# Down projections in seven-product blocks over all 22 k-tiles, one product at a time, with sums made by adding transfers

## The chip, the cores and the metric

One core of a Trainium2 chip runs the whole program. The metric is the device time of one execution in microseconds; the kernel before takes 2032.39 us (median of 3 runs, 2032.06 to 2033.12).

## The reference

Two layers (d_model 1024, d_ff 2816) of an encoder on 512 prompt and 64 sample frames. Each layer runs a half-step feed-forward, a mixing part, and a second half-step feed-forward; the feed-forward's last product, `@ wd`, is what changes.

```python
def ffn_half(x, g, wg, wu, wd):
    h = rmsnorm(x, g)
    return x + 0.5 * ((jax.nn.silu(h @ wg) * (h @ wu)) @ wd)

def layer(h, pos, cache, n1, w1g, w1u, w1d, nm, w_in, ..., w_out, n2, w2g, w2u, w2d):
    h = ffn_half(h, n1, w1g, w1u, w1d)
    z = rmsnorm(h, nm) @ w_in
    m, st = token_mix(z, pos, ...)
    h = h + m @ w_out
    h = ffn_half(h, n2, w2g, w2u, w2d)
    return h, st
```

`wd` has 2816 rows (22 k-tiles of 128) and 1024 columns (8 output tiles of 128). All 576 frames (tokens) are worked on together, in two halves of 288 columns. A final rmsnorm gives the outputs.

## The kernel before, in words

Everything is in float32, done as fp32r pairs: ACT copies an operand to its high part, DVE or POOL subtracts that from the operand for the low part, and a product of two operands takes three matmuls (high by high, high by low, low by high). A matmul here is a 128x128 weight tile by 288 columns.

The program has four feed-forward phases (two per layer), each a gate/up part (PE at L1515, in blocks of seven products in place of eight) and then a **down phase**, which is the change's subject. In it PE works on four pairs of output tiles:

- 14 k-tiles of every output go plainly: `product` (L1455 to L1464), 6 matmuls for one k-tile of one output, over slots of 7 tiles (448 KB) that SP loads (L700 to L727).
- 8 k-tiles (numbers 7 to 14) go in seven-product blocks for a pair of outputs: `block_set` (matmul at L1687), 84 matmuls each, weights from `down_raw` (1024 KB a pair).

The order is written out by hand for every engine: two outputs' first slots, `plain(2)`, then for g in 0 to 3 `block_set(g)` and `plain(g+3)`. The last output goes by halves of tokens in the last phase (`plain_by_halves`, L1655), with `early_tokens` between: square sums (L1921) and transposes (L1916) of tokens that are finished. A phase has 8 x 84 plain and 4 x 84 block matmuls, 1008.

Beside it ACT makes high parts (`high` L936, blocks L1083 and L1094); DVE makes low parts (L2344, L2109, L2078), the sums of weights (`down_combine`, L2060 to L2068) and of hidden tiles (`block_sum`), and adds outputs into the residual `h` as each pair is done (`add_down` L2001 and L2007, `block_third` L2044 and L2050). As outputs arrive, ACT and DVE turn them into the next part's operand (`absorb` L954, `absorb_low` L1981) and sum squares (`square_in_turn` L949, `add_square` L1987). POOL does nothing in a down phase; its first work after it is the low part of the mixing weights (L879), from ACT's high part (L936, slot ZIN), which ACT makes in `down_to_mixing` after output 5. The first mixing product, "z:k", needs that slot, and outputs 0 to 5 at its start.

Of the kernel before, what the change touches and what calls it, by code (L numbers as in the profile page):

```python
# [58 lines left out]
DOWN_SLOTS = 2 * KD  # L59
F1D = 0  # L60
ZIN = F1D + DOWN_SLOTS
AB = ZIN + len(WIN)
CC = AB + 6
F2D = CC + 2
SLOTS = F2D + DOWN_SLOTS
KEY_SLOT = ZIN + WIN.index("kpe")
assert all(x % RING == 0 for x in (F1D, ZIN, AB, F2D, SLOTS))
# [9 lines left out]
DOWN_ORDER = [16, 17, 18, 19] + list(range(7)) + [20, 21, 15]  # L77
DOWN_K = 7
NP = len(DOWN_ORDER)
BLOCK_K = 7  # L80
EVEN_K, ODD_K = slice(BLOCK_K, BLOCK_K + KD, 2), slice(BLOCK_K + 1, BLOCK_K + KD, 2)
X_PAIR = [0, 1, 2, 3, 2, 3, 2, 3]
SUMS_AT = [(3, 0), (3, 0), (3, 0), (1, 0), (1, 1)]
DOWN_PAIR = [0, 1, 3, 2, 2, 2, 2, 3]
H_PARTS = 8


def down_first(n):

    return (15, 15, 0, 0)[n] if n < 4 else (0, 15)[n % 2]  # L90


def down_tile_of(n):

    return n % 2 if n < 4 else n // 2


def down_unit(g, j):

    return ((0 if g % 2 else 4) + j) % 8  # L100


def down_set(ph, g):

    return 4 * ph + g
# [34 lines left out]
def slot_size(s):  # L140

    if F1D <= s < ZIN or F2D <= s < SLOTS:
        return DOWN_K * P
# [5 lines left out]
def raw_from(s):  # L149

    return P if F1D <= s < ZIN or F2D <= s < SLOTS else 0
# [227 lines left out]
def build(nc, a, outs):  # L379
    ctx = ExitStack()  # L380
    with ctx:
# [61 lines left out]
        fh = at("hidden_high", [P, KF, NT], F32R, act0 + KF * U)  # L443
        fl = at("hidden_low", [P, KF, NT], F32R, act0)
# [8 lines left out]
        b12 = at("b12", [P, KP, 2, HALF], F32R, act0 + 9 * U)  # L453
# [6 lines left out]
        td = at("down_parts", [P, 4, 2, 3, HALF], F32R, x0)  # L460
        tdf = at("down_full", [P, 4, 2, 3, HALF], F32, x0)
        down_raw = at("down_raw", [P, 4, 2, 2 * P], F32, x0 + 4 * 2 * 3 * HALF * 4)
        down_acc = at("down_sums", [P, 5, HALF], F32, x0 + 4 * 2 * 3 * HALF * 4 + 4 * 2 * 2 * P * 4)
# [73 lines left out]
        g_rows = at("gain_rows", [LATE_ROW + N_GAINS - EARLY_ROWS, P], F32, act0 + 14 * U)  # L537
        y_tok = at("y_tok", [P, 5, D_MODEL], F32, act0)
# [41 lines left out]
        fh_ready, f_ready = sem("hidden_high_ready"), sem("hidden_ready")  # L580
# [7 lines left out]
        y_ready, out_scaled = sem("y_ready"), sem("out_scaled")  # L588
        y_left, y_right = sem("y_left"), sem("y_right")
        last_half, last_h = sem("last_tile_half"), sem("last_h_half")  # L590
        down_in = sem("down_in")
        d_high, d_sum, d_used = sem("down_chunk_high"), sem("down_chunk_sum"), sem("down_chunk_used")
        d_low = sem("down_chunk_low")
        d_left, d_out, d_scaled, h_part = sem("down_left"), sem("down_out"), sem("down_scaled"), sem("h_part")
        dt_sum, dt_high, dt_ready = sem("down_t_sum"), sem("down_t_high"), sem("down_t_ready")
        h_by_act, plain_low = sem("h_by_act"), sem("plain_low")

# [33 lines left out]
        def _(sp):  # L631
# [29 lines left out]
            def gate_up(layer, w, w_up, w_gate):  # L661
# [6 lines left out]
                sp.wait_ge(low_ready, layer * SLOTS + ((F1D, F2D)[w] + RAW))  # L668
# [6 lines left out]
                else:  # L675
                    if w == 0:
                        sp.wait_ge(h_part, H_PARTS * (2 * layer))
                        stand_alone(sp)
                    load(0, 0)
                if w == 0:  # L680
                    sp.wait_ge(slot_used, layer * SLOTS + RING)
                    if layer == 0:
                        sp.wait_ge(x_in[3], 16)
# [16 lines left out]
            def down(layer, base_slot, w, phase):  # L700

                def plain(n):
                    k0, m = down_first(n), down_tile_of(n)
                    src = w[layer, k0 * P:(k0 + DOWN_K) * P, m * P:(m + 1) * P].rearrange("(k p) n -> p k n", p=P)
                    into(base_slot + n, layer, 0, [(tiles(base_slot + n, DOWN_K, 1), src)])

                def block_set(g):
                    d = down_set(phase, g)
                    if g == 0:
                        sp.wait_ge(prod_ready, (phase + 1) * KF)  # L710
                    else:
                        sp.wait_ge(d_low, 7 * d)
                    stand_alone(sp)
                    src = w[layer, BLOCK_K * P:(BLOCK_K + KD) * P, 2 * g * P:2 * (g + 1) * P].rearrange("(k p) n -> p k n", p=P)
                    sp.dma_start(down_raw[:, :, :, :].rearrange("p q e c -> p (q e) c"), src).then_inc(down_in, 16)

                for n in range(4):
                    plain(n)
                block_set(0)
                plain(4)  # L720
                plain(5)
                for g in range(4):
                    plain(2 * g + 6)
                    plain(2 * g + 7)
                    if g < 3:
                        block_set(g + 1)
                plain(14)  # L727
                plain(15)

            def w_in(layer, zs_):  # L730
                src = a["w_in"][layer].rearrange("(k p) n -> p k n", p=P)
                if zs_[0] == WIN[0]:
                    sp.wait_ge(h_part, H_PARTS * (2 * layer + 1))
                    stand_alone(sp)
# [24 lines left out]
            def mix_loads(layer):  # L759

                sp.wait_ge(slot_used, layer * SLOTS + (RING + ZIN))
# [84 lines left out]
            for layer in range(DEPTH):  # L846
                gate_up(layer, 0, a["w1_up"], a["w1_gate"])
                down(layer, F1D, a["w1_down"], 2 * layer)
                feed_mixing(layer)
                gate_up(layer, 1, a["w2_up"], a["w2_gate"])  # L850
                down(layer, F2D, a["w2_down"], 2 * layer + 1)
# [11 lines left out]
        def _(pool):  # L863
            pool.sem_inc(low_ready, RAW)
            low_of = lambda s, n: dict(out=wl[s % RING][:, 0:n], in0=raw[s % RAW][:, raw_from(s):raw_from(s) + n],
# [42 lines left out]
            def ffn(layer, w, d):  # L908
# [5 lines left out]
                pool.wait_ge(low_ready, layer * SLOTS + (d + RAW + DOWN_SLOTS))  # L914

            for layer in range(DEPTH):
                ffn(layer, 0, F1D)
                for s in range(ZIN, F2D):
                    low(layer, s, 0)
                ffn(layer, 1, F2D)  # L920
# [3 lines left out]
        def _(act):  # L924
            def high(layer, s, ahead=0):
# [3 lines left out]
                act.wait_ge(slot_used, layer * SLOTS + ahead + (s + 1))  # L929
                n = slot_size(s % SLOTS)  # L930
# [5 lines left out]
                nc.scalar.activation(wh[s % RING][:, 0:n], raw[s % RAW][:, raw_from(s):raw_from(s) + n], ACT.Copy).then_inc(high_ready, 1)  # L936
# [63 lines left out]
            def gate_up(layer, w, base_slot, slot_free):  # L1000
# [8 lines left out]
                def during(i, b):  # L1009
# [12 lines left out]
                    if last:  # L1022
                        for k in DOWN_ORDER[:4]:
                            split_hidden(ph, k)
                            if k == 17:
                                done(A12)
                                high(layer, base_slot)
                        done(S2)
                        high(layer, base_slot + 1)
# [423 lines left out]
        def _(pe):  # L1453
# [494 lines left out]
            for m in range(KD - 1):  # L1948
                y_chunk(2, m)
# [860 lines left out]
```

## Time and profile before

| what | value |
| --- | --- |
| median of 3 runs | 2032.39 us |
| span of the profiled execution | 2030.9 us |
| PE busy | 2015.1 us (99%) |
| DVE busy | 1669.0 us (82%) |
| ACT busy | 973.4 us (48%) |
| POOL busy | 356.0 us (18%) |
| moved by DMA | 175.39 MB, mean 86 GB/s |
| the four down phases | start at 272.21, 885.26, 1270.88 and 1883.90 us |

The profile is of one execution, whose span is 1.5 us under the median of the runs. The busy time of an engine is a sum over parts of the program with different limits; which engine holds the end in a part is read from the chain of waits, followed back from the last instruction.

### The profile page before, as it was taken

To read this page: it belongs to the slowest core of one execution; us is meant where nothing else is said; L and a number is where in the kernel's file an instruction comes from. 1 tells how busy PE (TensorE), PEld (TensorE's weight loads), DVE (VectorE), ACT (ScalarE), POOL (GpSimd) and SP (SyncE) were. 2 spreads that over 40 slices of the span, in tenths; PEclk is the share of its full clock that TensorE was granted. 3 is DMA by queue.
4 is the path that set the end of the run, shared out by engine and by line. 5 is a ranking of instruction groups with operands and counts; after the bars stand their busy time and mean duration, and the time that the engine had idled before them with its cause. 6 is when DMAs were issued, how large, how long until landed. Compare 5 with 4: busy or idle time off the path is not lost.

```text
span 2030.9 us, 40762 instructions
## 1 busy us (share of the span) xinstructions
PE 2015.1 (99%) x15326; PEld 1962.2 (97%) x15326; DVE 1669.0 (82%) x2459; ACT 973.4 (48%) x1772; POOL 356.0 (18%) x218
## 2 busy tenths in 40 slices
PE   9999999999999999999999999999999999999998
PEld 8999999999879999999999999999987899999998
DVE  7999998755667999998689999976467599999975
ACT  6544453354646444453364444434546464444533
POOL 1222200032111222200012222001321213222000
PEclk9999999999999999999999999999999999999999
DMA  4323232342122232322223322324221123232331
GB/s 135 104 83 103 84 93 85 88 111 67 35 55 84 84 103 83 103 86 86 79 85 103 103 83 82 113 79 114 74 69 45 50 76 104 85 101 80 95 98 66
DMA packets 235894, 175.39 MB, mean 86 GB/s; under 512 B 35200, under 2 KB 232064, under 8 KB 235776
## 3 DMA queue, kind: packets, MB, share of 16 engines
q1 hardware_dynamic: 233664, 171.68, 28.4%
q10 hardware_dynamic: 2112, 2.10, 0.3%
q8 instruction: 79, 1.29, 0.3%
q14 instruction: 39, 0.32, 0.1%
HBM read 170.14 MB, written 3.62 MB: 86 GB/s over the span
## 4 chain that ended last, share of the span: by engine, by line
PE 92%; DVE 4%; ACT 2%; issue 1%; DMA 0%; DVEq 0%; SPq 0%
PE pair L1515 43%; PE pair L1464 32%; PE pair L1687 9%; PE pair L1837 1%; PE pair L1557 1%; DVE t_parts L2187 1%; PE pair L1817 1%; PE pair L1828 1%; PE pair L1823 1%; PE pair L1860 1%; PE pair L1845 1%; PE pair L1655 1%; ACT square L943 1%; DVE t_parts L2470 0%; DMA x_tok<-in_x_sample_dram 0%
## 5 line engine op out<-in xcount | busy, mean ns | idle before, releaser
L1515 PE MATMUL pair<-t_parts,chunk_high 128*128 128x288 f32 x4480 | 893.7, 295 | 2.3 <-issue 1.7
L1515 PEld LDWEIGHTS pair<-t_parts,chunk_high 128*128 128x128 f32 x4480 | 718.7, 188 | 3.8 <-DVE chunk_low L2152 3.8
L1515 PE MATMUL pair<-t_parts,chunk_low 128*128 128x288 f32 x2240 | 661.1, 295 | 0.0
L1515 PEld LDWEIGHTS pair<-t_parts,chunk_low 128*128 128x128 f32 x2240 | 420.9, 188 | 0.0
L988 ACT ACTIVATE chunk_high<-chunk_sum 128x512 fp32r<-128x512 f32 x320 | 199.4, 631 | 380.2 <-DVE chunk_sum L2140 184.7
L885 POOL TENSOR_TENSOR chunk_low<-set_raw,chunk_high 128x512 fp32r<-128x512 f32 x160 | 229.9, 1446 | 719.0 <-ACT chunk_high L988 719.0
L879 POOL TENSOR_TENSOR w_low<-raw,w_high 128x1024 fp32r<-128x1024 f32 (+1 forms) x46 | 113.0, 2459 | 590.4 <-ACT w_high L936 590.4
L2152 DVE TENSOR_TENSOR chunk_low<-chunk_sum,chunk_high 128x512 fp32r<-128x512 f32 x320 | 207.1, 689 | 8.1 <-ACT chunk_high L988 0.5
L1464 PE MATMUL pair<-hidden_high,w_high 128*128 128x288 f32 x868 | 186.1, 296 | 0.0
L1464 PE MATMUL pair<-hidden_high,w_low 128*128 128x288 f32 x868 | 185.9, 296 | 0.0
L1464 PE MATMUL pair<-hidden_low,w_high 128*128 128x288 f32 x868 | 185.6, 295 | 0.0
L936 ACT ACTIVATE w_high<-raw 128x896 fp32r<-128x896 f32 (+2 forms) x110 | 108.7, 990 | 96.3 <-PE pair L1687 53.4
L988 ACT ACTIVATE chunk_high<-set_raw 128x512 fp32r<-128x512 f32 x240 | 145.7, 620 | 0.0
L1464 PEld LDWEIGHTS pair<-hidden_low,w_high 128*128 128x128 f32 x868 | 140.0, 189 | 0.0
L1464 PEld LDWEIGHTS pair<-hidden_high,w_high 128*128 128x128 f32 x868 | 139.7, 189 | 0.0
L1464 PEld LDWEIGHTS pair<-hidden_high,w_low 128*128 128x128 f32 x868 | 139.7, 189 | 0.0
L1464 PE MATMUL pair<-x_high,w_high 128*128 128x288 f32 x448 | 97.9, 300 | 0.0
L1464 PE MATMUL pair<-x_high,w_low 128*128 128x288 f32 x448 | 95.9, 296 | 0.0
L1464 PE MATMUL pair<-x_low,w_high 128*128 128x288 f32 x448 | 95.8, 295 | 0.0
L1007 ACT ACTIVATE outputs<-outputs 128x576 f32<-128x576 f32 x88 | 59.1, 686 | 75.3 <-DVE outputs L2221 75.3
L1094 ACT ACTIVATE chunk_high<-chunk_sum 128x512 fp32r<-128x512 f32 x64 | 39.1, 633 | 112.9 <-DVE chunk_sum L2060 96.1
L2135 DVE TENSOR_TENSOR chunk_sum<-set_raw 128x512 f32<-128x512 f32 x80 | 80.3, 1003 | 11.8 <-PE pair L1515 11.8
(312 smaller groups left out, 3833.5 us busy)
## 6 DMA issues: line engine op xcount, KB each, us to landing
set_raw<-in_w_gate_dram SPq DMA_DIRECT2D x44, 1024.0 KB, 5.3
set_raw<-in_w_up_dram SPq DMA_DIRECT2D x43, 1024.0 KB, 5.3
raw<-in_w_down_dram SPq DMA_DIRECT2D x64, 448.0 KB, 3.6
down_raw<-in_w_down_dram SPq DMA_DIRECT2D x16, 1024.0 KB, 5.1
raw<-in_w_in_dram SPq DMA_DIRECT2D x20, 512.0 KB, 3.9
raw<-in_w_in_dram SPq DMA_DIRECT2D x16, 256.0 KB, 3.9
raw<-in_w_out_dram SPq DMA_DIRECT2D x8, 512.0 KB, 3.4
raw<-in_w_out_dram SPq DMA_DIRECT2D x16, 256.0 KB, 3.9
```

The costliest lines, as they stand in the source:

```text
L879: nc.gpsimd.tensor_tensor(**low_of(s, slot_size(s))).then_inc(low_ready, 1)
L885: nc.gpsimd.tensor_tensor(out=cl[:, j], in0=set_raw[b][:, :, int(j == A12), 0:P], in1=ch[:, j].bitcast(F32), op=ALU.subtract).then_inc(low ...
L936: nc.scalar.activation(wh[s % RING][:, 0:n], raw[s % RAW][:, raw_from(s):raw_from(s) + n], ACT.Copy).then_inc(high_ready, 1)
L943: nc.scalar.activation(squares[m][:, :], h[:, m, :], ACT.Square).then_inc(sq_made, 1)
L988: nc.scalar.activation(ch[:, j], src, ACT.Copy).then_inc(chunk_high, 1)
L1007: nc.scalar.activation(g, g, ACT.Silu).then_inc(silu_done, 1)
L1094: nc.scalar.activation(ch[:, down_unit(g, j)], src, ACT.Copy).then_inc(d_high, 1)
L1464: mm = nc.tensor.matmul(ps[p][:, half, 0:HALF], w, x[:, half * HALF:(half + 1) * HALF], start=first and k == 0 and q == 0, stop=last and k ...
L1515: mm = nc.tensor.matmul(out, c[:, j, p, :], tr[p // 2][:, seat(p), x, t, :], start=p == 0 and n == 0, stop=p == KP - 1 and n == 2)
L1687: mm = nc.tensor.matmul(out, c[:, down_unit(g, j), p, :], block_part(t, p, x), start=p == 0 and k == 0, stop=p == KP - 1 and k == 2)
L2135: ins = nc.vector.tensor_tensor(cf[:, S1], block(b, 0, 1), block(b, 1, 1), ALU.add)
L2152: nc.vector.tensor_tensor(cl[:, j], src, ch[:, j].bitcast(F32), ALU.subtract).then_inc(low_by_dve, 1)
```

## The change

All 22 k-tiles now go in seven-product blocks: 11 pairs of k-tiles (k and k+11), outputs 0 to 3 against 4 to 7, tokens 0 to 287 against 288 to 575. A phase runs the seven products one after the other as **stages** M2, M1, M7, M6, M5, M3, M4, each for all of its four output tiles: 11 rows x 4 tiles x 3 matmuls = 132. A stage has three groups of rows (4, 4 and 3 rows, 1024, 1024 and 768 KB of weights), a group two **units** (a pair of output tiles each), so that a phase has 42 units, whose high and low parts stand in a ring of 4 buffers. M4 goes tile by tile, each over its three groups, and `tile_out_of` follows every tile.

- **Weights.** SP loads M2's, M1's, M5's and M4's blocks (buffers `down_weights` and `down_block`). POOL then makes the sums for M7, M6 and M3 in `down_block` one after the other, and those for M5 in three `down_weights` buffers, by transfers with an addition (`accum_op`), straight from the weights in HBM: 12 in a phase. The weights are read twice from HBM.
- **Hidden tiles.** DVE makes T3, T2 and T1 in place (`part_sum`); T4 is made by three adding transfers within SBUF.
- **Outputs.** ACT copies the sums of M2, M1, M7 and M6's first products out of PSUM (`keep_product`); DVE and six more adding transfers within SBUF (C11, C21, C22, and each of them into `h`) combine them. The first four outputs' other half is done in `pair_out`, when M3 ends, the last four's in `tile_out_of`.
- **The ends.** In the last phase `early_tokens` stands before M4's last tile and the squares begin with the outputs. ACT's high part of mixing's first slot stands after output 6 and the square of output 3.
- The buffers and slots of the old blocks go, and SP's loads of `w_in` wait for a unit of the down phase.

The core of the diff (POOL's part, PE's, and ACT's and DVE's where the prediction speaks of them):

```diff
+M2, M1, M7, M6, M5, M3, M4 = range(STAGES)
+GROUP_K = [4, 4, 3]
+IN_Z = (M1, M7, M6, M3)
+COPIED_AT = (5, 6, 11, 12, 17, 17, 18, 18)
...
+def ring_of(u):
+    return (u if u < TURN_AT else u + 2) % RING
...
+            def add_to(dst, k0, rows, cols, signal):
+                    src = weights[layer, k0 * P:(k0 + rows) * P, cols].rearrange("(k p) n -> p k n", p=P)
+                    stand_alone(pool)
+                    nc.gpsimd.dma_start(dst, src, accum_op=ALU.add).then_inc(signal, 16)
...
+                add_to_block(M7, KH, second)
+                for n in (12, 13, 14):
...
+                    add_to(wd[b][:, 0:rows, :], 4 * (n % GROUPS), rows, second, wd_added[n % GROUPS])
+                add_to_block(M6, 0, second, [0])
+                pool.wait_ge(m_copied, len(COPIED_AT) * ph + 4)
+                add_part(acc11, acc_u, c11_added)
+                add_to_block(M6, 0, second, [1, 2])
...
-                        if m in (5, 6):
-                            high(layer, ZIN + m - 5)
-                down(layer, 0, F1D, tail)
+                    absorb(m, count, layer * KD + G_MIX)
+                    if m == 0:
+                        down_square(layer, 0, 0)
+                    elif m > 3:
+                        down_square(layer, 0, m - 3)
+                    if m == 6:
+                        high(layer, ZIN)
...
+                for n in range(GROUPS * M4):
+                    stage, g = group_of(n)
+                    pe.wait_ge(x_low, N_GROUPS * ph + n + 1)
+                    for pp in range(2):
+                        u = 2 * n + pp
+                        if g == 0:
+                            room(stage, pp)
+                        lows_made(pe, ph, u + 1)
+                        for pl in range(2):
+                            mm = tile_of_unit(u, pl)
+                        mm.then_inc(w_used, 1)
+                for pp in range(2):
+                    room(M4, pp)
+                    for pl in range(2):
+                        for g in range(GROUPS):
+                            u = 2 * GROUPS * M4 + GROUPS * pp + g
...
+                        if pl == 0:
+                            mm.then_inc(tile_done, 1)
+                            if pp and between is not None:
+                                between()
...
+            def pair_out(ph, pp):
+                part = acc_u[:, 2 * pp:2 * pp + 2, :]
+                used_units(dve, ph, 2 * GROUPS * M3 + 5 + pp)
+                dve.wait_ge(c22_added, 32 * ph + 16)
+                nc.vector.tensor_tensor(part, halves(2 + pp), part, ALU.add).then_inc(m_sum, 1)
...
+                part_low(ph, 19)
+                unit_low(ph, 37)
+                part_low(ph, 20)
+                pair_out(ph, 0)
+                unit_low(ph, 38)
+                pair_out(ph, 1)
+                unit_low(ph, 39)
...
+                lows(0)
+                lows(1)
+                tile_out_of(ph, 0)
+                square_of(0)
+                unit_low(ph, 40)
+                lows(2)
+                unit_low(ph, 41)
+                lows(3)
+                tile_out_of(ph, 1)
+                lows(4)
+                square_of(1)
+                tile_out_of(ph, 2)
+                lows(5)
+                square_of(2)
+                lows(6)
+                square_of(3)
+                tile_out_of(ph, 3)
+                lows(7)
...
+                    for m in range(4):
+                        if m == 2:
+                            tile_out_of(ph, 0)
+                            unit_low(ph, 40)
+                            unit_low(ph, 41)
+                        dve.wait_ge(h_ready, count + m + 1)
+                        y_part(m, slice(0, NT))
+                        square_part(m, m, slice(0, NT))
+                    tile_out_of(ph, 1)
+                    for m in range(4, KD):
+                        dve.wait_ge(c22_added, 32 * (ph + 1))
+                        y_part(m, EARLY)
+                        if m < KD - 1:
+                            square_part(m, m, EARLY)
```

POOL, from the end of a gate/up part through the start of the down phase. Before, the low part of mixing's first slot comes next:

```order
L885 TENSOR_TENSOR chunk_low<-set_raw_74,chunk_high 128x512 [waits chunk_high]
L884 REGISTER_ALU
L885 TENSOR_TENSOR chunk_low<-set_raw_74,chunk_high 128x512 [waits chunk_high]
L911 REGISTER_ALU
L911 COMPARE_AND_BRANCH
L879 TENSOR_TENSOR w_low_55<-raw_49,w_high_51 128x1024 [waits high_ready,low_ready]
```

Now (`down_c_88` is the buffer of C11, `down_u` that of the kept products):

```order
L1008 DMA down_block<-in_w_down_dram 128x4x512 [waits down_block_in0,down_low]
L1008 DMA down_block<-in_w_down_dram 128x4x512 [waits down_block_in1,down_low]
L1008 DMA down_block<-in_w_down_dram 128x3x512 [waits down_block_in2,down_low]
L1008 DMA down_weights_79<-in_w_down_dram 128x4x512 [waits down_weights_in0]
L1008 DMA down_weights_80<-in_w_down_dram 128x4x512 [waits down_weights_in1]
L1008 DMA down_weights_81<-in_w_down_dram 128x3x512 [waits down_weights_in2]
L1008 DMA down_block<-in_w_down_dram 128x4x512 [waits down_block_added0,down_low]
L1012 DMA down_c_88<-down_u 128x1152 [waits product_copied]
L1008 DMA down_block<-in_w_down_dram 128x4x512 [waits down_block_added1,down_low]
L1008 DMA down_block<-in_w_down_dram 128x3x512 [waits down_block_added2,down_low]
```

The low part moves behind 21 transfers, and M6's second and third groups (the last two rows) stand behind M7's, M5's and C11's.

ACT, from the last weights of the first layer's first down phase into mixing. Before:

```order
L936 ACTIVATE w_high_53<-raw_49 128x896 [waits slot_used,raw_loaded0,down_chunk_used]
L936 ACTIVATE w_high_54<-raw_50 128x896 [waits slot_used,raw_loaded1,down_chunk_used]
L954 ACTIVATE x_high<-h,gains 128x576 [waits h_ready] x5
L949 ACTIVATE sq_tmp<-h 128x576 [waits h_ready,sq_added]
L954 ACTIVATE x_high<-h,gains 128x576 [waits h_ready]
L949 ACTIVATE sq_tmp<-h 128x576 [waits h_ready,sq_added]
L936 ACTIVATE w_high_51<-raw_49 128x1024 [waits slot_used,raw_loaded0]
```

Now:

```order
L1224 ACTIVATE w_high_54<-down_weights_83 128x768 [waits down_weights_in4,down_used]
L1096 ACTIVATE x_high<-h,gains 128x576 [waits h_ready] x3
L1091 ACTIVATE sq_tmp<-h 128x576 [waits h_ready,sq_added]
L1096 ACTIVATE x_high<-h,gains 128x576 [waits h_ready]
L1091 ACTIVATE sq_tmp<-h 128x576 [waits h_ready,sq_added]
L1096 ACTIVATE x_high<-h,gains 128x576 [waits h_ready]
L1091 ACTIVATE sq_tmp<-h 128x576 [waits h_ready,sq_added]
L1078 ACTIVATE w_high_51<-raw_49 128x1024 [waits down_used,slot_used,raw_loaded0]
```

The high part of mixing's slot (the last row of both) stood after outputs 0 to 5 and two squares; it stands now after outputs 0 to 6 and four squares (the first of them ahead of these rows).

DVE, where M3 ends and M4 starts, now (`down_u` in these rows is `pair_out`, `hidden_parts` M4's operand, `w_low` the units 36 to 39):

```order
L2125 TENSOR_TENSOR w_low_57<-down_weights_82,w_high_53 128x1024 [waits down_high]
L2119 TENSOR_TENSOR hidden_parts<-hidden,hidden_parts 128x4x288 [waits down_x_high]
L2125 TENSOR_TENSOR w_low_58<-down_weights_80,w_high_54 128x1024 [waits down_high]
L2119 TENSOR_TENSOR hidden_parts<-hidden,hidden_parts 128x3x288 [waits down_x_high]
L2146 TENSOR_TENSOR down_u<-pair,down_u 128x576 [waits c22_added,down_used]
L2148 SCALAR_TENSOR_TENSOR down_u<-down_u,rms 128x576 [waits down_sum]
L2152 TENSOR_TENSOR h<-down_u,h 128x2x288 [waits c11_added,down_sum]
L2125 TENSOR_TENSOR w_low_55<-down_weights_83,w_high_51 128x768 [waits down_high]
L2146 TENSOR_TENSOR down_u<-pair,down_u 128x576 [waits c22_added,down_used]
```

Unit 38's low part (the row of 768) stands behind the three operations of the first `pair_out`. Before, DVE made the last slots' low parts (L2344) right behind the last block's outputs (L2044, L2050), while PE had a whole plain output of 84 matmuls to work on.

## Rows read from the trace of the kernel before

**Rows 1.** The page: busy time by engine, granted clock in slices, chain by engine.
```profile
PE 2015.1 (99%) x15326; PEld 1962.2 (97%) x15326; DVE 1669.0 (82%) x2459; ACT 973.4 (48%) x1772; POOL 356.0 (18%) x218
...
PEclk9999999999999999999999999999999999999999
...
PE 92%; DVE 4%; ACT 2%; issue 1%; DMA 0%; DVEq 0%; SPq 0%
```
**Rows 2.** Chain of waits, second down phase; columns: start us, us, what.
```profile
885.26 33.60 PE pair L1464 x252
918.86 11.14 PE pair L1687 x84
...
997.03 22.39 PE pair L1464 x168
1019.42 12.89 PE pair L1557 x96
```
**Rows 3.** Busy time in that phase: us, PE, PEld, DVE, ACT, POOL, clock, DMA, GB/s.
```profile
885.30:1019.40 134.10, 134.10 (x1010) 134.10 (x1009) 105.18 (x141) 53.41 (x77) 2.40 (x1) 1.00 0.28 85
```
**Rows 4.** Groups of instructions by shape: busy us, mean ns of one, idle before.
```profile
L2050 DVE TENSOR_TENSOR h<-down_sums,h 128x576 f32<-128x576 f32 x32 | 22.7, 751 | 0.0
...
L1987 DVE TENSOR_TENSOR sq_sum<-sq_sum,sq_tmp 128x576 f32<-128x576 f32 x23 | 17.3, 753 | 0.9 <-ACT sq_tmp L949 0.7
...
L1191 ACT ACTIVATE chunk_high<-set_raw 128x1024 fp32r<-128x1024 f32 x16 | 16.8, 1047 | 7.7 <-PE pair L1464 4.5 <-issue 3.0 <-DMA set_raw<-in_w_up_dram 0.2
...
L949 ACT ACTIVATE sq_tmp<-h 128x576 f32<-128x576 f32 x23 | 15.4, 672 | 11.5 <-issue 7.8 <-DVE h L2007 3.7
...
L2465 DVE TENSOR_TENSOR chunk_low<-set_raw,chunk_high 128x1024 fp32r<-128x1024 f32 x12 | 14.7, 1221 | 1.9 <-ACT chunk_high L1191 1.9
...
L954 ACT ACTIVATE x_high<-h,gains 128x576 fp32r<-128x576 f32 x16 | 11.5, 766 | 20.1 <-DVE h L2007 20.1
...
L2109 DVE TENSOR_TENSOR hidden_low<-hidden,hidden_high 128x1152 fp32r<-128x1152 f32 x8 | 10.8, 1356 | 0.4
...
L1083 ACT ACTIVATE hidden_high<-hidden 128x1152 fp32r<-128x1152 f32 x8 | 9.2, 1152 | 0.0
...
L2032 DVE TENSOR_TENSOR down_sums<-pair,down_sums 128x288 f32<-128x288 f32 x16 | 7.3, 458 | 0.6
```
**Rows 5.** DVE's timeline in the first down phase: start us, us, what.
```profile
384.84 1.43 DVE L2044 SCALAR_TENSOR_TENSOR down_sums<-down_sums,rms 128x576 f32<-128x576 f32 x2
...
389.52 3.73 DVE L1981 SCALAR_TENSOR_TENSOR x_low<-h,gains,x_high 128x576 fp32r<-128x576 f32 x5
```
**Rows 6.** From the first down phase into mixing: the chain, ACT's and POOL's timelines.
```profile
384.01 28.79 PE pair L1464 x216
...
394.63 1.05 ACT L936 ACTIVATE w_high<-raw 128x1024 fp32r<-128x1024 f32 x1
...
395.82 2.40 POOL L879 TENSOR_TENSOR w_low<-raw,w_high 128x1024 fp32r<-128x1024 f32 x1 [138.11 <-ACT w_high L936]
```
**Rows 7.** Chain of waits, end of the run.
```profile
2006.86 8.33 PE pair L1655 x63
2015.20 0.79 PE pair L1921 x8
2015.98 1.80 PE pair L1916 x16
2017.79 2.80 PE pair L1655 x21
2020.59 0.77 PE pair L1916 x7
```
**Rows 8.** DMA queue (packets, MB, share of 16 engines) and an issue (KB, us to landing).
```profile
q1 hardware_dynamic: 233664, 171.68, 28.4%
...
down_raw<-in_w_down_dram SPq DMA_DIRECT2D x16, 1024.0 KB, 5.1
```

More of the change, by code:

```diff
@@ new lines, in ring_part, with hidden_part, parts_of @@
+        def ring_part(ring, u):
+            rows = GROUP_K[group_of(unit_group(u)[0])[1]]
+            return ring[ring_of(u)][:, 0:rows * 2 * P].rearrange("p (k c) -> p k c", k=rows)
+        def hidden_part(n):
+            stage, g = group_of(n)
+            k0 = (0 if stage in (M2, M3, M4) else KH) + 4 * g
+            return slice(k0, k0 + GROUP_K[g]), EARLY if stage in (M7, M5, M3) else LATE
+        def parts_of(n):
+            stage, g = group_of(n)
+            if stage == M4:
+                return [hr[:, 4 * g:4 * g + GROUP_K[g], cols] for cols in (EARLY, LATE)]
+            return [operand[x_buffer(n)][:, x, 0:GROUP_K[g], :] for x in range(2)]
@@ L698, in gate_up @@
                 stand_alone(sp)
[L700 to L712, printed above, removed]
-                    stand_alone(sp)
[L714 to L728, printed above, removed]
@@ L916, in _ @@
             for layer in range(DEPTH):
-                ffn(layer, 0, F1D)
-                for s in range(ZIN, F2D):
+                ffn(layer, 0)
+                down(layer, 0, a["w1_down"])
+                for s in range(SLOTS):
                     low(layer, s, 0)
-                ffn(layer, 1, F2D)
+                ffn(layer, 1)
+                down(layer, 1, a["w2_down"])
         @block.scalar
@@ new lines, in down_to_mixing @@
+                down(layer, 0)
+                for m in range(KD):
+                    if m == 2:
+                        unit_high(ph, 40)
+                        unit_high(ph, 41)
+                    absorb(m, count, layer * KD + G_MIX)
[5 more added lines that the diff above has]
+                        high(layer, ZIN)
+                    if m == 7:
+                        high(layer, ZIN + 1)
@@ new lines, in tile_of_unit @@
+                def tile_of_unit(u, pl):
+                    n, pp = unit_group(u)
+                    stage, g = group_of(n)
+                    out = ps[pp + 2 * (stage % 2)][:, pl, 0:HALF]
+                    xs, r = parts_of(n), ring_of(u)
+                    for k in range(GROUP_K[g]):
+                        c = slice((2 * k + pl) * P, (2 * k + pl + 1) * P)
+                        for i, (wt, x) in enumerate(((wh[r][:, c], xs[0]), (wh[r][:, c], xs[1]), (wl[r][:, c], xs[0]))):
+                            mm = nc.tensor.matmul(out, wt, x[:, k, :], start=g == 0 and k == 0 and i == 0,
+                                                  stop=g == GROUPS - 1 and k == GROUP_K[g] - 1 and i == 2)
+                    return mm
@@ L1941, in _ @@
                 gate_up(layer, 0, updates(layer, -1))
[L1942 removed]
+                down(layer, 0)
                 mixing(layer)
@@ new lines, in lows, with square_of @@
+                def lows(m):
+                    absorb_low(m, count + m, layer * KD + m, layer * KD + G_MIX + m)
+                def square_of(m):
+                    add_square(count + m, 2 * KD * layer + m)
+                down(ph)
+                lows(0)
[7 more added lines that the diff above has]
+                tile_out_of(ph, 1)
```

951 lines of the change are left out of this document (445 added, 506 removed).

## The prediction

> **What bounds the kernel now.** I read the page first: PE is busy 99% of the span, its clock is full in every slice, and the chain that ended last is PE for 92% [rows 1]. Only PE's own instructions, or new waits of PE, can then move the time. Second, the chain within a down phase: the pieces follow one another without a gap from 885.26 to 1019.42 us, 134.16 us for 1008 matmuls, 133.1 ns each, plain and block pieces alike [rows 2]. Third, the engines in that phase: DVE is busy 105 of 134 us, ACT 53, POOL 2.4, and DMA 28% at 85 GB/s [rows 3]. DVE is the engine with the least room; POOL and DMA have most. Last, the ends of the phases: into mixing PE runs on without a wait [rows 6], and so it does into the early tokens at the end of the run [rows 7]. All sums below are against the profiled span, 2030.9 us; the median is 1.5 us above it.
>
> **1. Fewer products.** Seven stages of 132 matmuls are 924 in place of 1008. 84 x 133.1 ns = 11.2 us a phase, **-44.7 us** in four. A stage is 132 x 133.1 ns = 17.57 us, a phase 123.0.
>
> **2. DVE and ACT between the ends.** A stage needs four weight units of 1024 and two of 768, and operand parts of 1152, 1152 and 864. ACT: 4 x 1.05 + 2 x 0.79 + 2 x 1.15 + 0.86 = 8.9 us; DVE: 4 x 1.22 + 2 x 0.92 + 2 x 1.36 + 1.02 = 10.5 us [rows 4], the 768 and 864 scaled from the wider ones. Both are under 17.57, so they are hidden by PE. With the in-place sums (9 of some 1.2 us), the pair sums, scalings and outputs (4 x 0.75, 3 x 1.5, 6 x 0.75, 8 x 0.46), DVE has some 99 of 123 us. It costs nothing on average; where its list comes in a heap, it does.
>
> **3. The start of M4.** Call T0 the end of M3. In a list where nothing waits DVE takes 0.71 us for 576 columns and 0.75 for a low part of `x` [rows 5]. The ring frees unit 38's buffer only 2.4 us before T0 (18 matmuls), ACT then makes its high part, and DVE's list to its low part is part 19, unit 37, part 20, three operations of `pair_out(0)`, unit 38. Part 20 ends near T0 + 0.85, the three at 2.95, unit 38 at 3.9. PE wants it at T0 + 3.2, after 24 matmuls: 0.8 us late with the hop, in four phases +3.2. From there the list is `pair_out(1)` 6.0, unit 39 7.2. Then in the phases before mixing two lows, tile 0, a square and unit 40: 7.2 + 1.5 + 0.9 + 0.7 + 1.2 = 11.5; PE wants it at 8.8 + 0.8 + 1.6 = 11.2. Late 0.3, twice 0.6. Before gate/up the list is 0.5 longer than PE's need, in the last phase 0.9 (four operations of 0.71, a tile, unit 40). Together **+5.2 us**.
>
> **4. Into mixing.** Before, ACT made the slot's high part at 394.63 and POOL its low part by 398.2, 8 us before the phase ended at 406.40 (384.01 plus 168 matmuls) [rows 6]; nothing waited. Now the high part stands behind output 6 and square 3, and those wait for DVE. From unit 40 at 11.5: low 12.2, unit 41 13.1, low 13.9, tile 1 14.8, low 15.5, square 16.3, tile 2 17.2, low 17.9, square 18.7. ACT's square 3 then takes 0.67, the high part 1.05, POOL 0.14 + 2.40: 23.0. M4 ends at 17.57 + 1.1 = 18.7. PE waits 4.3 us, twice: **+8.6 us**.
>
> **5. The last phase.** The early tokens come before the last tile, at 13.2 + 0.8 + 0.9 = T0 + 14.9. The squares and gains they need begin only with the outputs: unit 41 13.0, four operations 15.9, tile 1 16.8, six of 288 columns 19.3 at 0.42. PE waits 4.4 us: **+4.4 us**. Before, the pieces joined [rows 7]. The work after the last matmul, 10.3 us from 2020.59 to the end, I leave as it is: one tile's square, gain and transposes stay in both.
>
> **6. The adding transfers.** No row of before has one, so I bound them. The nearest row is the plain load of the same 1024 KB, 5.1 us to landing; all loads of the queue moved 171.68 MB in 28.4% of 2030.9 us, 298 GB/s while they ran, 3.52 us for 1024 KB [rows 8]. What decides is M6's weights: they need M7's sums first, and POOL's queue puts M5's three adds, and for the second group C11's, ahead of them. From the phase's start, 7.25 groups of plain loads (M1, M2's rest, M5, M4's first) take 25.5 us. Ahead of M6's first group landing are 6.5 groups of adds, ahead of its second 8.06. They are due 3 x 17.57 - 1.05 - 1.22 = 50.4 us, and 6.4 later, 56.8. At the load's price they land at 25.5 + 22.9 + 1.5 = 49.9 and 25.5 + 28.4 + 1.5 = 55.4, just in time (1.5 is the landing's part of 5.1 beyond 3.5): 0 is the lower end. At 1.1 times that, the first is 1.8 us late, **+7.2 us** in four phases; I take this, near the only row there is, with a little for the second operand that an addition has to read. At 1.5 times, the second is 12.8 late, +51; at twice, 26.9, +108. Those are the upper ends. POOL issues in order: while it waits for C11's copy, M6's rest waits too, but that copy is made at 38.5 us, before the queue of bytes is through.
>
> The Trainium skill (DMA: Bandwidth & Descriptors, "Anatomy of one DMA — SWDGE (gpsimd) path") gives a transfer issued by GpSimd about 2.0 us and its bytes over 436 GB/s. An estimate from that is 4.4 us for 1024 KB, of which 2.4 are movement; by it the adds are in time, this term is 0 and the sum 7.2 lower. It does not speak of additions, and no run here shows one.
>
> **Sum.** -44.7 + 5.2 + 8.6 + 4.4 + 7.2 = -19.3; span 2011.6, median **2013 us**. The gain is gone when the adds make each phase 6.6 us late (26.4 over four): 25.5 + 28.4r + 1.5 = 56.8 + 6.6, r = 1.28, a group in 4.5 us.
>
> **Rivals.**
> *A, the ends don't wait.* DVE's list at M4 is shorter than I count, and the adds are hidden: -44.7 and a few us, 1988 to 2000. For it: rows of DVE overlap by some hundredths. Against: the order puts ACT's high part behind output 6 whatever DVE's pace. 0.10.
> *B, the adds take about 1.5 times a load (slower).* The place is ACT's unit 18 and 20, the first of M6, waiting for `down_block`. -44.7 + 18.2 + 51.2 = +24.7, about 2057, from 2030 to 2064; it decides from 4.5 us a group on. For it: the margin at the load's price is only 0.5 us. Against: DMA is 28% busy in this phase [rows 3]. 0.22.
> *C, adds at half a load's rate (slower).* Each element is read twice, once from HBM and once from its destination, over the same engines. -44.7 + 18.2 + 107.6 = +81, about 2113. 0.14: no row excludes it. The Trainium skill (Collectives: The Full Stack, "The bandwidth ceiling: the fold count and why AG ≠ RS ≠ AR") says that a reducing transfer ran at half the copy's rate as its two source reads share one ring. That was between cores, and nothing here shows it.
> *D, other waits eat the gain.* POOL issues late, as M5's adds and C11's copy hold up M6's in its order, or PE's `room` waits for sums at each stage; 3 to 8 us a phase more: 2025 to 2040. The change then does not do what it says. 0.12.
>
> **How the numbers follow.** My forecast has 0.42, its own range 2000 to 2024. The range 1995 to 2062 takes the forecast, D, nearly all of B and half of A; it leaves C and the other half of A out. About 0.2% (4 us) is what a measurement of this kernel tells from no change, 2028.3 to 2036.5. Faster: forecast 0.42, A 0.10, a third of D 0.04, so 0.56. Same: half of D and a little of B, 0.08. Slower: most of B 0.20, C 0.14, the rest of D 0.02, so 0.36.
>
> **What would show it.** Right: 924 matmuls in a phase's chain at about 133 ns; in M1 to M5 no wait of PE longer than 2 us; a wait of about 4 us before "z:k" ended by POOL's low part; about 1 us at M4's start ended by DVE; about 4 before the early tokens. Landing of a 1024 KB add in 5 to 6 us. Wrong: PE waiting for units 18 or 20 by many microseconds, with the add to `down_block` as what released ACT (B, C); a phase of 123 us with no waits at its end (A); POOL's issues late with the DMA queue empty (D).

## The result: slower, 2065.87 us against 2032.62

| | median us | runs | ratio to before, 95% interval |
| --- | --- | --- | --- |
| before | 2032.62 (2032.06 to 2033.12) | 4 | |
| the change | 2065.87 (2065.63 to 2066.64) | 4 | 1.0165 [1.0151, 1.0179] |

The forecast was 2013 us, the range 1995 to 2062; the time lies 3.9 us above the range. The profiled execution of the changed kernel has a span of 2064.1 us, 33.2 more than before.

The page of the changed kernel's profile: engines, DMA queues (packets, MB, share of 16 engines), and one kind of add (KB, us to landing).

```profile
PE 1991.1 (96%) x14990; PEld 1933.3 (94%) x14990; DVE 1653.6 (80%) x2307; ACT 1042.5 (51%) x1787; POOL 460.9 (22%) x302
...
q1 hardware_dynamic: 184064, 171.68, 26.7%
q0 software_dynamic: 37184, 66.79, 18.2%
...
down_block<-in_w_down_dram POOLq DMA_DIRECT2D x24, 1024.0 KB, 11.2
```

PE has 336 matmuls fewer than in [rows 1], as it should, and is busy 24 us less, but the span is longer: PE now stands idle for 73 us, where it stood idle for 16. The adds are the new queue q0; the plain load of the same size landed in 5.1 us [rows 8], the add in 11.2.

What PE waited for (us in total, times, longest):

```profile
PE pair L1780 <- DVE down_operand L2119: 37.5, 8, 8.7
PE pair L1593 <- POOL w_low L965: 7.3, 2, 3.7
PE pair L1780 <- DVE w_low L2125: 6.7, 6, 1.5
PE pair L2018 <- ACT sq_tmp L1287: 4.8, 1, 4.8
```

The first row is the new one that counts: 34.0 of its 37.5 us are one wait of 8.3 to 8.7 us in each phase, at the start of M6. The second is the wait before mixing's "z:k", the third M4's start, the last the early tokens. The first row names DVE's `down_operand`; the chain shows what DVE itself was late for. Here is the chain of the last down phase around M6 and M3 (start us, us, what):

```profile
1940.37 21.41 DMA down_block<-in_w_down_dram
...
1961.91 1.06 ACT w_high L1224
...
1964.14 1.05 DVE hidden L2107
1965.19 1.28 DVE down_operand L2119
1966.52 13.53 PE pair L1780 x82
...
1988.93 17.36 DMA down_c<-down_u
```

An add of 1024 KB takes 21.4 us from its issue; behind it come ACT's high part, DVE's low part of unit 18, and then, because they stand behind that in DVE's list, an in-place sum and a low part of the operand which would have been free earlier. The last row is C21's add, 576 KB in 17.4 us, which the four M3 stages waited for by 0.5 to 1.6 us.

The rate of the stream, in stretches of the first down phase (it starts at 272.06), and the phase as a whole; columns as in [rows 3]:

```profile
282.00:287.00 5.00, 5.00 (x40) 5.00 (x39) 5.00 (x5) 2.86 (x3) 0.00 (x0) 1.00 1.05 387
302.00:307.00 5.00, 5.00 (x40) 5.00 (x39) 4.55 (x5) 3.18 (x3) 2.95 (x3) 1.00 1.13 204
272.00:408.45 136.45, 125.94 (x926) 124.76 (x924) 101.39 (x106) 70.10 (x80) 26.21 (x21) 0.96 0.92 202
```

The DMA engines are taken up in both stretches (column DMA, 1.05 and 1.13). While plain loads run they move 387 GB/s; once the adds run, 204. The trace says the same packet by packet: SP's plain packets of 2048 bytes take 85 ns (median), the adds of weights, also 2048 bytes a packet, 178. And the phase took 136.4 us to its end, against 134.2 before [rows 2]. Its clock is 0.96, which is the second thing. The clock around the wait at M6, microsecond by microsecond:

```profile
324.00:325.00 1.00, 0.93 (x7) 0.69 (x6) 0.00 (x0) 0.00 (x0) 0.00 (x0) 1.00 1.11 205
...
327.00:328.00 1.00, 0.00 (x0) 0.00 (x0) 0.00 (x0) 0.00 (x0) 0.00 (x0) 0.50 1.10 217
...
334.00:335.00 1.00, 1.00 (x6) 1.00 (x6) 1.00 (x2) 0.93 (x2) 0.00 (x0) 0.50 1.15 209
...
338.00:339.00 1.00, 1.00 (x10) 1.00 (x9) 0.00 (x0) 0.47 (x1) 0.84 (x1) 1.00 1.14 193
```

PE stops at 324.9, its granted clock goes from 2.4 to 1.2 GHz (1.00 to 0.50) while it is idle, and stays there until about 337, 4 us after PE began again. Matmuls then start 240 ns apart in place of 133 (column x, which counts every matmul that a microsecond touches, has 6 in place of 10). Summed over all such microseconds (PE's busy time times what the clock lacked), the half clock costs 16.8 us in the run; counted by the 240 and 133 ns it is 15. Before it cost nothing, the clock being full while PE worked [rows 1].

So: -44.7 for the matmuls, +56.3 for the four waits above, +16.8 for the clock behind waits make +28.4 of the measured 33.2. Of the 4.8 that are left, 1.0 is other idle time of PE; the remainder lies in PE's busy time, and I have not assigned it.

### The profile page after: what moved, and what is told of

The parts are those of the page before. It is cut to its first block and busy times, and to the rows that moved or that the text cites. A ratio compares the mean times of both kernels' runs of the same rounds, so it can differ in the third digit from the quotient of the medians.

```text
span 2064.1 us, 39923 instructions
## 1 busy us (share of the span) xinstructions
PE 1991.1 (96%) x14990; PEld 1933.3 (94%) x14990; DVE 1653.6 (80%) x2307; ACT 1042.5 (51%) x1787; POOL 460.9 (22%) x302
## 3 DMA queue, kind: packets, MB, share of 16 engines
q0 software_dynamic: 37184, 66.79, 18.2%
## 5 line engine op out<-in xcount | busy, mean ns | idle before, releaser
L1780 PE MATMUL pair<-down_operand,w_high 128*128 128x288 f32 x2112 | 429.5, 299 | 37.5 <-DVE down_operand L2119 37.5
L1130 ACT ACTIVATE chunk_high<-chunk_sum 128x512 fp32r<-128x512 f32 x320 | 199.5, 631 | 380.3 <-DVE chunk_sum L2197 184.7
L1780 PEld LDWEIGHTS pair<-down_operand,w_high 128*128 128x128 f32 x2112 | 344.7, 191 | 39.4 <-DVE down_operand L2119 39.4
L1780 PE MATMUL pair<-down_operand,w_low 128*128 128x288 f32 x1056 | 314.7, 298 | 0.0
L1780 PEld LDWEIGHTS pair<-down_operand,w_low 128*128 128x128 f32 x1056 | 202.2, 191 | 0.0
L2125 DVE TENSOR_TENSOR w_low<-down_block,w_high 128x1024 fp32r<-128x1024 f32 (+1 forms) x96 | 107.0, 1132 | 91.2 <-ACT w_high L1224 91.2
L1224 ACT ACTIVATE w_high<-down_block 128x1024 fp32r<-128x1024 f32 (+1 forms) x96 | 93.9, 982 | 109.3 <-DMA down_block<-in_w_down_dram 70.1
L1215 ACT ACTIVATE down_operand<-hidden 128x1152 fp32r<-128x1152 f32 (+1 forms) x72 | 78.0, 1083 | 85.4 <-PE pair L1780 74.7
L2119 DVE TENSOR_TENSOR down_operand<-hidden,down_operand 128x1152 fp32r<-128x1152 f32 (+1 forms) x72 | 90.3, 1254 | 34.1 <-ACT down_operand L1215 34.1
L1008 POOL DMA_DIRECT2D down_block<-in_w_down_dram x36 | 48.5, 1348 | 211.2 <-DVE w_low L2125 167.5
## 6 DMA issues: line engine op xcount, KB each, us to landing
down_block<-in_w_down_dram POOLq DMA_DIRECT2D x24, 1024.0 KB, 11.2
```

Source lines behind the costliest of these rows:

```text
L1130: nc.scalar.activation(ch[:, j], src, ACT.Copy).then_inc(chunk_high, 1)
L1215: nc.scalar.activation(parts_of(n)[0], hid[:, tiles, cols], ACT.Copy).then_inc(x_high, 1)
L1224: nc.scalar.activation(ring_part(wh, u), src, ACT.Copy).then_inc(w_high, 1)
L1780: mm = nc.tensor.matmul(out, wt, x[:, k, :], start=g == 0 and k == 0 and i == 0, stop=g == GROUPS - 1 and k == GROUP_K[g] - 1 and i == 2)
L2119: nc.vector.tensor_tensor(low, hid[:, tiles, cols], high.bitcast(F32), ALU.subtract).then_inc(x_low, 1)
L2125: nc.vector.tensor_tensor(ring_part(wl, u), src, ring_part(wh, u).bitcast(F32), ALU.subtract).then_inc(w_low, 1)
```

## The experiments

**Is it the addition, or POOL's queue?** The 12 weight transfers of a phase without the addition, so that the sums of weights are not formed; the nine adds within SBUF stay:

```diff
-                    nc.gpsimd.dma_start(dst, src, accum_op=ALU.add).then_inc(signal, 16)
+                    nc.gpsimd.dma_start(dst, src).then_inc(signal, 16)
```

> POOL's 12 transfers of weights in a phase write the second block over the first in place of adding it, so the sums of weights are not formed; order, sizes, queue and waits are those of the changed kernel. Theory T (the addition halves the rate): these transfers land in 5 to 7 us, the DMA rows go up to near 390 GB/s, the wait at M6 goes, about 2021 to 2026. Rival Q (a transfer issued by POOL is slow whether it adds or not): landing times stay at 10 to 20 us, and the time within 10 us of 2066.

2015.11 us, ratio 0.9915 [0.9895, 0.9935]. What PE waits for:

```profile
PE pair L1593 <- POOL w_low L965: 7.3, 2, 3.6
PE pair L1780 <- DVE w_low L2125: 5.6, 8, 1.0
PE pair L2018 <- ACT sq_tmp L1287: 4.8, 1, 4.8
```

The stretch of the first phase that had 204 GB/s, and POOL's queue:

```profile
302.00:307.00 5.00, 5.00 (x40) 5.00 (x39) 3.88 (x5) 3.40 (x4) 0.79 (x2) 1.00 0.99 377
...
q0 software_dynamic: 25920, 66.79, 12.5%
```

The row of 37.5 us is gone, the rate is 377 in place of 204, and the same 66.79 MB take up 12.5% in place of 18.2%. It is the addition, not the queue or its issuing: 50.8 us of the time. Two other things change with the addition, and the traces settle both. POOL's instruction for one of them takes 0.77 us in place of 1.29 (medians), but M6's first transfer of the first phase was issued at nearly the same time (306.26, and 307.12 with the addition) and landed after 8.2 us in place of 21.4. And the plain packets on POOL's queue hold 4096 bytes in place of 2048; they take 159 ns, as SP's of 4096 bytes do (161), so that the adds' 178 ns for half as many come neither from the queue nor from the size of the packet (SP's plain ones of 2048 take 85).

**Is it what stands ahead of M6?** M6's first two adds ahead of M5's three on POOL, its third behind the first of them:

```diff
-                for n in (12, 13, 14):
-                    ...
-                add_to_block(M6, 0, second, [0])
+                add_to_block(M6, 0, second, [0, 1])
                 pool.wait_ge(m_copied, len(COPIED_AT) * ph + 4)
                 add_part(acc11, acc_u, c11_added)
-                add_to_block(M6, 0, second, [1, 2])
+                add_to_weights(12)
+                add_to_block(M6, 0, second, [2])
+                add_to_weights(13)
+                add_to_weights(14)
```

> Only POOL's order changes: M6's adds (groups 0 and 1 at once, then group 2) stand ahead of M5's three. Theory T (bytes: adds move at about 207 GB/s, and M5's 2.75 groups were ahead of M6's in the stream): M6's first add lands some 14 us earlier, the waits of 8.3 to 8.7 us at M6 go, and with each about 2 us that PE lost at half clock behind it: 4 x 10.5 = 42 us, so about 2024. M5's adds then land just in time. Rival Q (POOL's issuing itself is late, whatever the bytes): the order among the transfers gives at most the few us between the issues, 2055 or more. Rival D (the chain M7's sum, low part, M6's add is too long by itself): under 10 us gained.

2078.89 us, 1.0227 [1.021, 1.0244]: slower, and no theory of mine had that. The wait at M6 went, as T says, but a longer one came at M3, 12.6 to 14.2 us a phase. PE's waits:

```profile
PE pair L1783 <- DVE down_operand L2122: 54.3, 4, 14.2
```

DVE's timeline in the first phase:

```profile
357.66 1.22 DVE L2128 TENSOR_TENSOR w_low<-down_block,w_high 128x1024 fp32r<-128x1024 f32 x1
375.03 1.36 DVE L2141 SCALAR_TENSOR_TENSOR down_c<-down_c,rms 128x1152 f32<-128x1152 f32 x1 [16.16 <-DMA down_c<-down_u]
```

DVE stands 16 us before the scaling of C21, with the low parts for M3 behind it in its list. C21's add had been issued at 344.4 and needed over 30 us, behind M5's, M3's and T4's adds in the same stream. In the changed kernel, as I read it, the wait at M6 had given the stream 8 us to catch up. So the stream of adds is the bound, and with these bytes in it the order only chooses who waits.

**The ends alone, and both.** ACT's high parts of mixing's slots earlier, unit 38 ahead of `pair_out`, the early tokens behind the second group of the last tile:

```diff
-                    if m == 6:
+                    if m == 3:
                         high(layer, ZIN)
-                    if m == 7:
+                    if m == 6:
                         high(layer, ZIN + 1)
...
-                pair_out(ph, 0)
                 unit_low(ph, 38)
+                pair_out(ph, 0)
                 pair_out(ph, 1)
...
+                            if g == 1 and pl and pp and between is not None:
+                                between()
```

and output 5's low part ahead of `tile_out_of(ph, 2)`.

> Only the ends of the phases change: ACT makes mixing's first high part behind output 3 and the second behind output 6, DVE the low part of output 5 before tile 2; unit 38's low part stands before pair_out; the early tokens stand behind the second group of the last tile. Theory T (each wait costs its length, and those over about 3 us the clock behind them too): before mixing 3.6 + 1.7 us twice, at M4's start 1.0 to 1.5 in each phase, at the early tokens some 3 of 4.8 and 3 of clock: 10.6 + 5 + 6 = 22, about 2044. Rival (DVE's list is the limit there, and the next item is late in their place): under 10 us gained, 2056 or more.

2065.3 us, no gain over 2065.87. The rival held:

```profile
PE pair L1780 <- DVE down_operand L2119: 37.7, 8, 8.7
PE pair L1780 <- DVE w_low L2125: 12.4, 4, 4.2
PE pair L1610 <- DVE sq_sum L2084: 5.7, 2, 3.2
```

The wait before z:k is gone and so are the early tokens' 4.8 us, but M4's went from 6.7 to 12.4, and 5.7 stand where mixing sums its squares. DVE's list is full there; what is moved forward moves something else back.

> The edits of the POOL order and of the ends together. Theory T: the two gains add up, 42 + 22 = 64, about 2002, under the kernel before. If the ends only become visible when M6's wait is there, or M5's adds are late now, less: 2015 to 2025.

2077.6 us, as the POOL order alone: its waits at M3 (54.2 us) are the same.

**Fewer bytes in the stream, by POOL.** The nine additions within SBUF as POOL instructions, alone, with the order of above, and with the ends moved further (low parts of units 38 to 41 ahead of the outputs):

```diff
-                    nc.gpsimd.dma_start(dst[:, :, :], src[:, :, :], accum_op=ALU.add).then_inc(signal, 16)
+                    nc.gpsimd.tensor_tensor(out=dst[:, :, :], in0=dst[:, :, :], in1=src[:, :, :], op=ALU.add).then_inc(signal, 16)
```

> The changed kernel with the nine additions within SBUF (C11, C21, C22, their additions to h, and T4) made by POOL as instructions in place of adding transfers; the 12 additions of weights stay. Theory T (one stream of adding bytes at about 207 GB/s is the bound): 5.2 of 16.7 MB a phase leave the stream, 25 us of it, but ahead of M6's first group there was only C11's, under 2.8 us. The wait at M6 shrinks to 6 to 8.5 us, the small waits at M3 go: 2048 to 2061. Rival P (POOL's instructions hold up the transfers queued behind them, or share DVE's path): 2066 or more.

> M6's adds ahead of M5's, and the nine additions within SBUF made by POOL. Theory T: the order takes the wait from M6, as the run before showed, and the shorter stream takes it from M3, where C21's addition had come 14 us late. What is left are the waits of the run with plain transfers: 2013 to 2020, faster than the kernel before by 0.6% or more. Rival (the bytes of the weights alone are too many, so some stage waits whatever the order): 2030 or more.

> The run before with the ends moved: DVE's low parts of units 38 to 41 ahead of the outputs, mixing's high parts behind outputs 3 and 6, output 5's low part ahead of tile 2, the early tokens behind the second group of the last tile. Theory T: M4's waits go (1.0 each and 0.7), so does the one before z:k (3.6 and the clock behind it), but the sum of squares behind z:k then waits some 3.5 us as DVE has the squares of four outputs left; the early tokens wait less by 3 and keep the clock. 2000 to 2008. Rival (DVE's list is the limit and every item moved makes another late, as in the first trial of the ends): within 3 us of the run before.

2093.18, 2052.49 and 2051.98 us: ratios to before 1.0299 [1.0282, 1.0316], 1.0102 [1.0085, 1.0119] and 1.0094 [1.0077, 1.0111]. Fewer bytes alone leave M6's waits at 8.3 to 8.7 us and add one of 4.3 at M5. Order and fewer bytes together take both long waits away, but the one at M5 stays, 4.3 to 4.5 us in each phase (17.9 in all). POOL's and DVE's timelines in the second of these kernels, first phase:

```profile
337.66 7.75 POOL L1012 TENSOR_TENSOR hidden<-hidden 128x1152 f32<-128x1152 f32 x3
...
338.89 7.75 DVE L2122 TENSOR_TENSOR down_operand<-hidden,down_operand 128x1152 fp32r<-128x1152 f32 x1 [1.44 <-ACT down_operand L1218]
346.56 1.21 DVE L2128 TENSOR_TENSOR w_low<-down_weights,w_high 128x1024 fp32r<-128x1024 f32 x1
```

DVE's low part, 1.36 us elsewhere [rows 4], takes 7.75 us, beside POOL's three additions for T4, which also take 7.75 together. That is the second half of rival P, a path shared with DVE; whether POOL's instructions also hold up the transfers behind them was not taken apart. M4's waits are 12.2 us in all, against 5.6 in the run with plain transfers (in the first phase a part of M4's operand takes DVE 3.84 us beside POOL's addition into `h`), and the half clock costs 18.4 us against 7.7. With M5's 17.9 that makes 35.2 of the 35.5 us by which the span of this profile lies above that of the run with plain transfers. The ends again gained nothing.

**The clock.** 70 transposes of the identity ahead of PE's wait at M6:

```diff
+                    if stage == M6 and g == 0:
+                        room(stage, 0)
+                        for _ in range(70):
+                            nc.tensor.transpose(ps[2][:, 0, 0:P], ident[:, :], ident[:, :])
```

> The changed kernel with 70 transposes of the identity by PE ahead of its wait at M6, into the pair of banks that M6 then starts afresh; nothing else waits for them. Theory C (PE's clock falls while PE stands idle, and the half speed behind the wait costs about 2 us each time): the wait's end stays, PE then runs at full clock, 4 x 2 = 8 us less, about 2058. Rival (the clock falls for another reason, such as the transfers): no change, or slower if the transposes outlast the wait.

2061.59 us, 4.3 less (one of its four executions took 2065.59). The matmuls behind the wait run at full clock (the same microsecond as above):

```profile
334.00:335.00 1.00, 1.00 (x10) 1.00 (x9) 1.00 (x2) 0.89 (x2) 0.00 (x0) 1.00 1.15 215
```

The sum of the half clock over the run falls from 16.8 to 8.1 us, 8.7 less, as theory C wants. Half of that came back: the waits at M3 grew to 1.7 to 2.1 us, as C21's add still lands when the stream has got to it. In the same trace the wait of 1.9 us at M3 in the first phase has four microseconds behind it whose clock is 0.50 to 0.67, so that a short wait can cost as much again. It need not: behind the other three waits at M3, of 1.7, 1.7 and 2.1 us, the clock stayed at 1.00.

**Fewer bytes, by DVE.** T4, C21 and C22 added by DVE, with M6's adds first; the same with unit 38 and the early tokens moved; and with the old order of M6 and M5:

```diff
+            def t4_sum(ph, g):
...
+                nc.vector.tensor_tensor(hid[:, rows, LATE], hid[:, rows, LATE], hid[:, far, LATE], ALU.add).then_inc(t4_added[g], 16)
...
+            def add_u(ph, name):
...
+                nc.vector.tensor_tensor(acc[:, :, :], acc[:, :, :], acc_u[:, :, :], ALU.add).then_inc(signal, 1)
...
+                    elif n in (9, 10, 11):
+                        t4_sum(ph, n - 9)
                     elif n == 14:
+                        add_u(ph, "c21")
                         scale_sums(ph, "c21")
...
```

> M6's adds ahead of M5's, and T4, C21 and C22 added by DVE as instructions (five of some 1.35 us and 1.0 us, in its list behind M6's and M5's groups) in place of adding transfers; C11 and the three additions to h stay transfers. Theory T (the stream of adding bytes is the bound, and what comes last in it makes PE wait): 2.8 of 16.7 MB a phase leave it, and nothing that DVE waits for in its list stands behind M3's adds any more: no wait at M6 nor at M3, about 2015, the time of the run with plain transfers, and under the kernel before. Rival V (DVE, with 105 of 123 us, becomes late): waits of 1 to 4 us at several units, 2030 or more. Rival S (the shared path of POOL and DVE was not what cost the run with POOL's instructions): waits at M5 of some 4 us stay, about 2045.

> The run before with unit 38's low part ahead of pair_out and the early tokens behind the second group of the last tile. Theory T: 1.0 us a phase at M4's start and 4.8 us plus the half clock behind it at the early tokens, so 6 to 10 us less, 2005 to 2009. Rival (another item of DVE's list is late in their place): within 3 us of the run before.

> The changed kernel with T4, C21 and C22 added by DVE; M5's adds still ahead of M6's. Theory T: nothing that leaves the stream was ahead of M6's first group, so M6's wait stays at 8.3 to 8.7 us with its clock, and only what follows gets shorter: 2052 to 2062. Rival (the total of the bytes alone counts, wherever they stand): half of M6's wait goes, 2045 or less.

| edit | median us | ratio to before, 95% interval |
| --- | --- | --- |
| DVE's additions and the order | 2015.47 | 0.9921 [0.9907, 0.9934] |
| the same, unit 38 and early tokens moved | 2011.94 | 0.9902 [0.9887, 0.9917] |
| DVE's additions, old order | 2058.78 | 1.0133 [1.0117, 1.0148] |

PE's waits with the old order: one row, all of it at M6.

```profile
PE pair L1771 <- DVE down_operand L2110: 33.7, 4, 8.8
```

With the new order the row is absent; this is the whole list above 2.1 us:

```profile
PE pair L1587 <- POOL w_low L966: 7.3, 2, 3.7
PE pair L1774 <- DVE w_low L2119: 5.6, 8, 1.0
PE pair L2012 <- ACT sq_tmp L1281: 4.8, 1, 4.8
```

And the first phase, which starts at 271.5 here, in one row (columns as in [rows 3]):

```profile
272.00:396.30 124.30, 123.13 (x922) 122.44 (x920) 107.20 (x110) 69.91 (x80) 20.48 (x16) 1.00 0.88 198
```

The adds still move about 200 GB/s, and PE no longer waits for them. The two edits don't add up one by one: the order alone costs 13 us, DVE's additions alone gain 7, both together gain 50, as each takes away the wait that the other only moves. DVE is busy 107 of 124 us and is late nowhere new. The second version is the fastest that ran, 20 us under the kernel before; there the early tokens wait 1.6 us in place of 4.8, but M4 waits 6.6 in all in place of 5.6, so that it gained 3.5 of the 6 to 10 expected.

## Why the prediction was wrong

**The step that failed is term 6**, "at 1.1 times that, the first is 1.8 us late, +7.2 us in four phases". The price of an add was taken near the plain load's 3.52 us for 1024 KB. The adds moved 204 GB/s with the DMA engines taken up, so 1024 KB took 5.1 us, 1.45 times 3.52; the break-even that the text gave was 4.5. With 5.1, the text's own sum has M6's first group landing at 25.5 + 6.5 x 5.1 + 1.5 = 60 us where it was due at 50.4 (in the last phase it landed at 56.9), at the place that rival B named, "ACT's unit 18 and 20, the first of M6". B's 2057 was 9 us short, and its chance of 0.22 too low. The run with plain transfers gives the term its measured size: 50.8 us, not 7.2, the clock behind its waits included. The argument against B, that DMA is 28% busy in this phase, was a row of the kernel before; with the adds the share is 92%.

Two errors lie in that term. The load's price was the mean over all loads of the queue (298 GB/s), and most of its packets are small: in the trace of before 1024 bytes take 46 ns, 512 bytes 27, and 2048 bytes 84. The changed kernel's loads of these weights go in packets of 2048, and their rate was 387. The add's was 1.9 times less than that, so C had the factor and B the price, because C halved the wrong rate. The Trainium skill (Collectives: The Full Stack, "The bandwidth ceiling: the fold count and why AG ≠ RS ≠ AR") has 62 against 32 GB/s between cores for a copy and a reduction, 1.93; within this core 387 against 204 is 1.90, and the trace agrees. That two reads on a ring are the reason is not shown here.

**A term was missing: the clock.** The prediction priced every wait by its length. In the changed kernel the half clock behind waits costs 16.8 us more, and in the run with plain transfers the half clock still costs 7.7: 4.4 behind waits, and 3.3 in the first 20 us of the program, which the change does not touch. That is most of why that run, 2015.1, lies above the 2006 which the text's sum gives without term 6 (2013 less 7.2).

**A part that made it worse was DVE's order.** Unit 18's low part and two items behind it made the 6.2 us by which the add was late (ACT began the unit at 328.67, due at 322.5) into a wait of 8.3. This is read from the timelines; no run took the two items away.

**What held.** Term 1: 924 matmuls, and a phase of 124.8 us with 1.0 of waits (forecast 123.0) when the adds are out of the way. Term 3: 5.2 forecast, 6.7 measured, and 5.6 where the adds are not late. Term 4: 8.6 forecast, 7.3 measured. Term 5: 4.4 forecast, 4.8 measured. The statement that DVE and ACT are hidden between the ends: there is no such wait in the last runs, even with more on DVE. Rival D, POOL issuing late: ruled out by the plain transfers, which had its order and its queue and issued M6's first transfer only 0.9 us earlier.

## What to carry to other kernels

A transfer that adds is not priced by a transfer that copies: here it moved half as much, and a phase that saves 8% of its matmuls lost that and more to 17 MB of adds. When one stream is the bound, a new order for it only chooses who waits; look for what can leave the stream, and for which engine has room without sharing a path with a busy one (DVE had it, POOL not). And price a wait of PE by its length and by what the granted clock does behind it.

## What the runs showed of the hardware

- Plain transfers from HBM on a full queue moved 387 GB/s, adding ones 204 to 207. An adding packet of 2048 bytes took 178 ns, a plain one 85. The packets of the additions within SBUF took 112 ns for 1152 bytes and 366 for 4608, which is 0.08 to 0.10 ns a byte, as for the adds from HBM (0.09); no plain transfer within SBUF ran beside them.
- A DVE instruction with two operands in SBUF stood still while POOL ran such an instruction: 7.75 us in place of 1.36. The Trainium skill (SBUF — State Buffer, "Who interferes with whom") says that a DVE instruction with two SBUF inputs contends with a GpSimd instruction that reads SBUF, over a port pair that is an exclusive lock. The trace agrees and adds to it: DVE's instruction, begun during the first of three POOL instructions in a row, ended 1.2 us after the third.
- PE's granted clock went from 2.4 to 1.2 GHz during every wait of 8.3 to 8.7 us, and PE then worked 3.3 to 5.5 us at the half clock before it came back; behind the early tokens' wait of 4.8 us it was 7.5.
- Shorter waits went both ways, so that a wait's length alone did not tell. A wait of 3.6 us before "z:k" lowered the clock in both layers of the changed kernel, but only in the second layer of the run with plain transfers; of the four waits of 1.7 to 2.1 us at M3 in the run with transposes, one lowered it. Behind the changed kernel's waits of 0.5 to 1.6 us at M3 and M4 it stayed at 1.00. So the split by length in the expectation for the ends alone does not hold.
